# The modulation's ninth and eleventh chunk: products with the condition on GpSimd instead of TensorE

### What does this kernel compute?

```python
mod = jax.nn.silu(c) @ w_ada[l] + b_ada[l]           # [1, 1024] @ [1024, 6144]
sh1, sc1, g1, sh2, sc2, g2 = jnp.split(mod, 6, axis=-1)
u = modulate(rmsnorm(h, norm_mix_g[l]), sh1, sc1)    # xn * (1 + scale) + shift
...                                                  # u @ w_in, retention, sparse attention, u @ w_gate
h = h + g1[:, None, :] * ((ga * y_ret + gb * y_dsa) @ w_o[l])
u2 = modulate(rmsnorm(h, norm_ffn_g[l]), sh2, sc2)
h = h + g2[:, None, :] * hier_moe(u2, ...)
```

### What was edited?

For chunks 8 and 10, GpSimd scales each k-tile of the weights by its column of the condition (a per-partition scalar), in place, and adds the eight k-tiles in three steps (2048, 1024 and 512 elements) into `SN`. The product on TensorE and the copy on ScalarE fall away for them. The sum over the 128 partitions stays on TensorE: for chunk 8 four products of a 128x128 part of `SN` with four columns of ones take the place of the four transposes, and VectorE copies where it reduced; for chunk 10 the product with ones was there before. A chunk's buffers now count as used when GpSimd's last add is done. On GpSimd, chunk 8 stands between the two softmax scalings and ahead of the load of the retention's decay, chunk 10 behind the retention's variance.

```diff
--- before.py
+++ after.py
@@ -120,6 +120,7 @@
 LEVEL_AFTER = [0, 1, 3, 4, 6, 7, 9, 10, 11]
 
 ADA_COL = {6: 2, 7: 2, 8: 3, 9: 3}
+ADA_POOL = (8, 10)
 
 
 def piece_parts(I, i, r):
@@ -388,7 +389,7 @@
     S.dve_gather, S.dve_rows, S.dve_put = of("dve_gather"), of("dve_rows"), of("dve_put")
 
     S.pool_set, S.pool_head, S.pool_dsa = of("pool_set"), of("pool_head"), of("pool_dsa")
-    S.pool_ret, S.pool_res, S.pool_moe = of("pool_ret"), of("pool_res"), of("pool_moe")
+    S.pool_ret, S.pool_res, S.pool_moe, S.pool_ada = of("pool_ret"), of("pool_res"), of("pool_moe"), of("pool_ada")
     S.pool_hgrn, S.pool_moba = of("pool_hgrn"), of("pool_moba")
     return S
 
@@ -469,7 +470,13 @@
 
 
 def ada_used(S, j):
+    if j // 2 in ADA_POOL:
+        return S.pool_ada.at(j // 2, 7)
     return S.ada.at("p", j if j < 8 else j | 1)
+
+
+def ada_landed(S, j):
+    return S.ada_in[j % 4 if j < 8 else j % 2 if j < 20 else j - 16].at(j)
 
 
 def sp_program(sp, T, S, I, out):
@@ -617,6 +624,21 @@
     rope_add("rq", T.ZC[0])
     rope_add("rk", T.ZC[1])
 
+    def ada_sum(n):
+        q.wait_ge(*S.act_head.at("cs"))
+        lo, hi = ada_place(T, 2 * n), ada_place(T, 2 * n + 1)
+        for h, w in enumerate((lo, hi)):
+            q.wait_ge(*ada_landed(S, 2 * n + h))
+            for j in range(4):
+                pool.tensor_scalar(w[:, j, :], w[:, j, :], T.CS[:, 4 * h + j, 0:1], None, ALU.mult).then_inc(*S.pool_ada(n, "scaled"))
+        q.wait_ge(*S.pool_ada.at(n, "scaled"))
+        pool.tensor_tensor(lo, lo, hi, ALU.add).then_inc(*S.pool_ada(n, "four"))
+        q.wait_ge(*S.pool_ada.at(n, "four"))
+        pool.tensor_tensor(lo[:, 0:2, :], lo[:, 0:2, :], lo[:, 2:4, :], ALU.add).then_inc(*S.pool_ada(n, "two"))
+        q.wait_ge(*S.pool_ada.at(n, "two"))
+        q.wait_ge(*S.ada.at("s", n - 1))
+        pool.tensor_tensor(T.SN[:, :], lo[:, 0, :], lo[:, 1, :], ALU.add).then_inc(*S.pool_ada(n, 7))
+
     def scale(tt):
 
         Lv = logit_view(T, tt)
@@ -625,6 +647,7 @@
             pool.tensor_scalar(Lv[:, h, :], Lv[:, h, :], st[:, 80 + 8 * tt + h:81 + 8 * tt + h], None, ALU.mult).then_inc(*S.pool_dsa("scaled", tt, h))
 
     scale(0)
+    ada_sum(8)
     q.wait_ge(*S.dve_dsa.at("logit", 1, 1, 1))
     pool.dma_start(T.BI[:, :], I["decay"]).then_inc(*S.decay_in(0))
     scale(1)
@@ -639,6 +662,7 @@
     q.wait_ge(*S.pool_ret.at("var"))
     pool.tensor_tensor(rs, rs, T.mhalf[:, 0:16].rearrange("p (t h) -> p t h", t=2), ALU.pow).then_inc(*S.pool_ret("rstd"))
 
+    ada_sum(10)
     q.wait_ge(*S.act_sq.at(0, 1))
     pool.tensor_scalar(st[:, 8:10], st[:, 480:482], 1e-6, None, ALU.add).then_inc(*S.pool_res("first half"))
     q.wait_ge(*S.pool_res.at("first half"))
@@ -757,7 +781,11 @@
         q.wait_ge(*copied)
         if m_free[1]:
             q.wait_ge(*m_free[1])
-        if n in ADA_COL:
+        if n in ADA_COL and n in ADA_POOL:
+            q.wait_ge(*S.pool_set.at("ones"))
+            for j in range(4):
+                r = pe.matmul(PM[1][:, 4 * j:4 * j + 4], sn[:, 128 * j:128 * j + 128], T.ones[:, 0:4], start=True, stop=True)
+        elif n in ADA_COL:
             for j in range(4):
                 r = pe.transpose(PM[1][:, 128 * j:128 * j + 128], sn[:, 128 * j:128 * j + 128], ident)
         else:
@@ -784,7 +812,7 @@
         m_free[0] = S.act_ada.at(i)
 
     def ada_spread(i):
-        ada_sum(i, T.SN[:, :], S.act_ada.at(i))
+        ada_sum(i, T.SN[:, :], S.pool_ada.at(i, 7) if i in ADA_POOL else S.act_ada.at(i))
 
 
     def att_logits(done, name, tt, g, qT, kT, ready):
@@ -972,7 +1000,6 @@
     logits(1, 1)
     uses("rg1", 2, 3, A, u)
     ada_spread(7)
-    ada_product(8)
     uses("rg1", 3, 4, A, u)
     chunk_freed("rg1", S.act_gate.at("rg1", 0), S.act_gate.at("rg1", 1))
     uses("ga0", 0, 3, A, u)
@@ -1084,7 +1111,6 @@
 
     uses("wo0", 0, 2, A, merged)
     m_cols("M", ("ro0", "ro1"), 4)
-    ada_product(10)
     m_cols("M", ("ro0", "ro1"), 6)
     uses("wo0", 2, 4, A, merged)
     chunk_freed("wo0", S.dve_res.at("gained", 0, 0), S.dve_res.at("gained", 0, 1))
@@ -1711,7 +1737,6 @@
     gate_silu(S.act_gate, "rg0", lambda tt: T.RGS[:, tt, 0:512], roped)
     his_to(AT["ga0", 2])
     exps(S.act_dsa, S.dve_dsa, 1)
-    ada_copy(8)
     his_to(AT["ga0", 3])
     gate_silu(S.act_gate, "rg1", lambda tt: T.RGS[:, tt, 512:1024], roped)
     his_to(AT["ga1", 2])
@@ -1754,7 +1779,6 @@
     his(2)
     cols("M", 4, T.Ah)
     his(1)
-    ada_copy(10)
     cols("M", 6, T.Ah)
     his(2)
 
@@ -2040,6 +2064,9 @@
             dve.tensor_reduce(T.mcols[:, 0:2, 2 * n:2 * n + 2], v, AX.X, ALU.add).then_inc(*S.dve_ada(n))
         elif n in ADA_COL:
             m, c = ADA_COL[n], 4 * (n % 2)
+            if n in ADA_POOL:
+                dve.tensor_copy(T.mcols[:, m, c:c + 4], T.PM[1][:, 0:16:4]).then_inc(*S.dve_ada(n))
+                return
             v = T.PM[1][:, :].rearrange("p (j g c) -> p j g c", j=4, g=4)[:, :, :, 0]
             dve.tensor_reduce(T.mcols[:, m, c:c + 4], v, AX.X, ALU.add).then_inc(*S.dve_ada(n))
         else:
```

### Where does the old version spend its time?

One profiled execution on the slowest core, in us unless ns is written; L12 is line 12 of the kernel. 1 busy time (PEld: TensorE's weight loads), 2 busy tenths in 40 slices (PEclk: granted clock), 3 DMA queues, 4 the chain that ended last, 5 costly groups with the idle time before them and its releaser, 6 DMA issues.

```text
span 682.6 us, 10431 instructions
## 1 busy us (share of the span) xinstructions
PE 661.7 (97%) x4082; PEld 467.6 (68%) x4082; DVE 466.9 (68%) x835; ACT 355.7 (52%) x568; POOL 66.7 (10%) x74
## 2 busy tenths in 40 slices
PE   3999999999999999999999999989999999999997
PEld 1887666767788887763323332678888897888886
DVE  1546898754569776486686657788997675747764
ACT  2344522665534535456676767477334576744341
POOL 1003120305002000000000002010006210300000
PEclk9999999999999999999999999999999999999999
DMA  9999688939734896779999999635445754555531
GB/s 283 356 275 384 220 296 321 341 141 382 258 95 153 289 331 207 223 241 341 350 372 350 350 367 368 200 109 165 128 127 153 216 184 154 159 166 192 165 121 61
DMA packets 107711, 163.74 MB, mean 240 GB/s; under 512 B 9616, under 2 KB 52461, under 8 KB 107534
## 3 DMA queue, kind: packets, MB, share of 16 engines
q1 hardware_dynamic: 105758, 155.18, 68.9%
q0 software_dynamic: 1904, 7.90, 3.3%
HBM read 161.98 MB, written 1.08 MB: 239 GB/s over the span
## 4 chain that ended last, share of the span: by engine, by line
PE 85%; DVE 7%; ACT 2%; DMA 2%; SPq 2%; POOL 1%; issue 1%; DVEq 0%; ACTq 0%; POOLq 0%
PE p L684 18%; PE p L1207 18%; PE p L686 17%; PE p L685 17%; PE p L753 2%; DMA s_raw<-in_w_in_dram 2%; PE p L1376 2%; PE p L742 2%; DVE s_rawr L1998 2%; PE p L799 1%; POOL s_L L625 1%; PE p L1185 1%; PE p L811 1%; DVE s_PP L2109 1%; PE p L765 1%
## 5 line engine op out<-in xcount | busy, mean ns | idle before, releaser
L1546 ACT ACTIVATE s_hi<-s_raw 128x1024 fp32r<-128x1024 f32 x142 | 147.0, 1056 | 112.9 <-PE p L686 53.1
L1998 DVE TENSOR_TENSOR s_rawr<-s_raw,s_hi 128x1024 fp32r<-128x1024 f32 x142 | 174.9, 1247 | 38.0 <-ACT s_hi L1546 37.8
L684 PE MATMUL p<-s_hi,s_Ah 128*128 128x512 f32 (+1 forms) x384 | 154.1, 401 | 0.6 <-DVE s_Al L2017 0.3
L686 PE MATMUL p<-s_hi,s_Al 128*128 128x512 f32 (+1 forms) x384 | 148.3, 386 | 0.0
L685 PE MATMUL p<-s_rawr,s_Ah 128*128 128x512 f32 (+1 forms) x384 | 148.1, 386 | 0.0
L684 PEld LDWEIGHTS p<-s_hi,s_Ah 128*128 128x128 f32 x384 | 72.2, 188 | 26.2 <-issue 7.2
L686 PEld LDWEIGHTS p<-s_hi,s_Al 128*128 128x128 f32 x384 | 72.1, 188 | 15.2
L685 PEld LDWEIGHTS p<-s_rawr,s_Ah 128*128 128x128 f32 x384 | 72.3, 188 | 12.7
L1207 PE MATMUL p<-s_put,s_XG 128*32 128x512 f32 x256 | 54.2, 592 | 0.0
L684 PE MATMUL p<-s_Ah,s_hi 128*128 128x256 f32 x160 | 46.5, 291 | 3.3 <-DVE s_rawr L1998 1.6
L685 PE MATMUL p<-s_Al,s_hi 128*128 128x256 f32 x160 | 45.2, 283 | 0.0
(11 more groups left out here) (423 smaller groups left out, 1093.1 us busy)
## 6 DMA issues: line engine op xcount, KB each, us to landing
s_raw<-in_w_in_dram SPq DMA_DIRECT2D x80, 512.0 KB, 4.6
s_WX<-in_w_exp_down_dram SPq DMA_DIRECT2D x13, 1024.0 KB, 10.0
s_GS<-in_w_ada_dram SPq DMA_DIRECT2D x12, 1024.0 KB, 7.5
s_WX<-in_w_exp_gate_dram SPq DMA_DIRECT2D x24, 512.0 KB, 7.5
s_WX<-in_w_exp_up_dram SPq DMA_DIRECT2D x24, 512.0 KB, 8.7
s_raw<-in_w_gate_dram SPq DMA_DIRECT2D x16, 512.0 KB, 9.5
s_GS<-in_w_ada_dram SPq DMA_DIRECT2D x8, 512.0 KB, 8.8
s_raw<-in_w_ret_out_dram SPq DMA_DIRECT2D x8, 512.0 KB, 3.6
```

Source lines behind the costliest of these rows:

```text
L684: pe.matmul(o, xh, wh, start=start, stop=False)
L686: return pe.matmul(o, xl, wh, start=False, stop=stop)
L1546: act.activation(high_place(T, i), raw_place(T, i), ACT.Copy).then_inc(*S.hi(i))
L1998: dve.tensor_tensor(low_place(T, i), raw_place(T, i), high_place(T, i).bitcast(F32), ALU.subtract).then_inc(*S.lo_dve(i))
```

### How long did it take before?

| | before |
|---|---|
| time, median of 3 | 683.76 us (683.71 to 683.98) |
| profiled execution, own time | 683.94 us |
| profiled execution, span | 682.6 us |
| PE (TensorE matmul) busy | 661.7 us, 97% |
| DVE (VectorE) busy | 466.9 us, 68% |
| ACT (ScalarE) busy | 355.7 us, 52% |
| POOL (GpSimd) busy | 66.7 us, 10% |
| DMA, mean | 240 GB/s |
| granted TensorE clock | full speed in all 40 slices |

### What did the forecast say?

TensorE was taken as the bound, busy 661.7 of 682.6 us. A 3.2 us loss at the ninth chunk less a 1.9 us gain at the eleventh gave +1.3 us, near 685.1 us, range 681.2 to 688.0.

### Faster or slower?

New time over old: 1.0127, so slower.

| | after | before |
|---|---|---|
| time, median of 4 | 692.18 us (691.64 to 694.41) | 683.87 us (683.71 to 684.01) |
| ratio, 95% interval | 1.0127 (1.0114 to 1.0139) | |
| profiled execution, span | 690.3 us | 682.6 us |
| PE busy | 662.1 us, 96% | 661.7 us, 97% |
| DVE busy | 474.0 us, 69% | 466.9 us, 68% |

The change costs 8.3 us (692.18 - 683.87). TensorE has 28 matmuls fewer and is busy as long as before, partly because some of its matmuls run at half clock; GpSimd works 47 us more.

A forecast was written before the change was run, and what follows sets the result against it.

The forecast's parts named there:

- 3.2 us of loss at the ninth chunk: Ninth chunk: late gate weights and decay load make it lose about 3.2 us against before rather than gain 1.9.
- 1.9 us of gain at the eleventh: Eleventh chunk: weights land some 14 us before use, so taking its product off TensorE gains 1.9 us.
- The mechanism at the ninth chunk: Ninth chunk: buffers come free only when GpSimd's sum is ready, near 153.5 us, delaying tenth-chunk loads and gate weights behind.
- the term for the late issue: SyncE's queue at the tenth chunk's loads, issued at 151.08 us before: moves by 2.5 us.
- The multiplications: GpSimd's eight multiplications of 128x512: estimated 1.1 us each, 9 us, from those of 256 at 0.92 us.
- The adds: GpSimd's adds of 2048, 1024 and 512 elements: 9 to 11 us, from an add of 512 at 1.57 us.
- its way past 687 us: Ninth chunk: VectorE's traffic slows the adds, sum ends at 156 us or later, second softmax scaling slips; no separate chance.
- The decay's load: Held on GpSimd behind the sum, it shares transfers with SyncE's queue, for another 1 to 2 us.
- the 0.6 us that the piece had to spare before: First gate piece: TensorE used it at 165.24 us, only some 0.6 us after its low part.
- its ideal of 3.8 us less: Ninth and eleventh chunks: both products of 16 small matmuls leave TensorE, ideally 3.8 us less.
- its way to 680.2 us: Long GpSimd adds cost less per element, sum done by 150 us, no late transfer, both products gained; no separate chance.
- A rival that fell: Follow-up rival, 164 to 171 us: half clock is a large part of the loss; busy TensorE saves 2.5 to 3 us.

### Why was the prediction wrong?

The direction was right, the size was not: 685.1 us was forecast, with a top of 688.0, and 692.18 us were measured. The forecast took 3.2 us of loss at the ninth chunk, less 1.9 us of gain at the eleventh. Alone, the ninth chunk on GpSimd costs 7.1 us and the eleventh 1.6: the first was 3.9 us short, the second 3.5.

**The main cause.** GpSimd frees the two 1 MB buffers of the ninth chunk at 156.2 us, where the product on TensorE freed them at 151.0. The tenth chunk's loads wait for these buffers, and SyncE issues in order, so the gate piece behind them waits as well. The load of the decay stands behind the same sum on GpSimd, and the DMA engines move 3 GB/s from 150 to 156 us instead of 381. The piece lands 7.0 us later and TensorE begins it 6.4 us later. With the ninth chunk alone on GpSimd the kernel takes 691.21 us against 684.1; with the same work on GpSimd and the tenth chunk's weights in buffers of their own it takes 684.14. The buffers are 7.1 of the 8.3 us; the decay's share below lies inside these 7.1, since the decay is as late in that run and does no such harm once the weights are there.

**The mechanism at the ninth chunk was forecast; the term for the late issue was half of what came.** The multiplications were taken as 1.1 us each, from those of 256 elements (0.92 us); a line through those of 128 and 256 elements (0.82 and 0.92 us) gives the same. They took 1.70 us each, 13.6 us for eight instead of 9, and the shortest single one still 1.56; two short forms were no measure of a longer one. The adds were forecast well in sum, 9 to 11 us against 9.3 (4.62 + 3.33 + 1.30). So the sum ended at 156.2 us and not at 153.5, and the issue of the loads moved by 5.1 us and not by 2.5. The forecast had a sum that ends at 156 us as its way past 687 us, but from adds slowed by VectorE; the adds were not, and with all eight multiplications at the shortest 1.56 us the sum would have ended only 1.1 us earlier. The decay's load, which stands behind the sum on GpSimd, was to take 1 to 2 us more: the time from issue to use on ScalarE grew from 11.17 to 13.07 us, and with the decay issued behind the second softmax scaling instead the kernel takes 690.38 us, 1.8 us less. That term held. Together, 5.1 us of later issue and 1.9 of longer loading, less the 0.6 us that the piece had to spare before, make the 6.4 us.

**The ninth chunk's product is no gain either.** The forecast's sum did not use it, but its ideal of 3.8 us less and its way to 680.2 us did, at 1.9 us. It is gone even with the tenth chunk's weights in buffers of their own: 684.14 us against 684.1. GpSimd's add of 2048 elements holds a VectorE operation of 8 columns for 2.10 us instead of 0.17, which delays the exponentials and a high part behind them (0.6 us of wait on TensorE). The fold and the attention transposes close by take 1.2 us more than before; part of that is a wait for the second softmax scaling, which takes GpSimd 10.57 us in that run instead of 7.25.

**The eleventh chunk was forecast to gain 1.9 us, and it loses.** This is a step that failed in its mechanism. The forecast asked only whether its data would be in time, and it was: the sum was ready at 266.4 us and used at 277.4. What was not asked was what stands right around the product on TensorE. Alone, this chunk on GpSimd makes 685.67 us against 684.1. Two things are in it. GpSimd's long adds run while VectorE adds the merged branches, and VectorE's operations with two SBUF inputs take 3.58 us instead of 1.23 and 2.17 instead of 0.69; TensorE waits 1.67 us for them in that run. With these two adds cut down to 16 elements (most of the sum left out) the kernel takes 683.21 us. And the product had filled the time that ScalarE and VectorE need for the merged columns: without it TensorE waits 1.07 us for them, so that only 0.9 of the 1.9 us is left as gain.

The Trainium skill has this hold in "SBUF — State Buffer", section "Who interferes with whom": a VectorE instruction with two inputs in SBUF contends with a GpSimd instruction that reads SBUF, and the second one blocks until the first is done, while one with at most one SBUF input does not, unless it runs in a mode that uses both ports. The trace agrees: 3.58 us for the low part that met the add of 2048, 0.67 us against 0.68 for the operations with one input in PSUM. The same page of the Trainium skill counts `tensor_scalar` among the operations that can enter such a mode; the 2.10 us of the 8-column one agree. The Trainium skill's "GPSIMD Engine Reference", section 3.1, gives 4497 ns for a two-input add of 2048 fp32; here it took 4.62 us.

**A rival that fell.** TensorE's granted clock drops to 0.50, the lower level of 1.2 GHz, after its wait of 3.6 us, and from 165 to 171 us all its rows take about twice as long. It looks like 2 to 3 us of loss. With 30 transposes put into TensorE's wait the clock stays at 1.00, the rows are short, and the gate piece begins at 171.90 us instead of 171.63: TensorE waits for the piece's low part, ready at 171.6 us in the changed kernel. That kernel takes 693.68 us, 1.5 us more than the changed one, but at the eleventh chunk the two are level within 0.1 us (267.08 against 266.98); the rest arises where its clock falls to 0.85, between 270 and 280 us, and why it falls there is open.

The two chunks alone add up to 8.7 us (7.1 + 1.6), together they cost 8.3.

### What carries over to other kernels?

Before work goes to a slow engine, ask when that engine lets go of its inputs, not when its result is wanted: a result that was ready 4.5 us before its use cost 7 us here, since the next load in an in-order queue waited for the buffer. Look also at what the removed work was filling; on a full engine an operation between a transpose and its consumer can be half free. And price a long GpSimd operation by what VectorE does beside it, above all operations with two SBUF inputs on the critical path.

### What did the runs show of the hardware?

- A GpSimd multiplication by a per-partition scalar of 128x512 fp32 took at best 1.56 us, more than the add of two tensors of that size (1.30 us). The groups of GpSimd, changed kernel, by form:

```profile
L633 POOL TENSOR_SCALAR s_GS<-s_GS,s_CS 128x512 f32<-128x512 f32 x8 | 13.6, 1716 | 0.0
L633 POOL TENSOR_SCALAR s_L<-s_L,s_CS 128x512 f32<-128x512 f32 x4 | 8.3, 2085 | 0.0
L640 POOL TENSOR_TENSOR s_SN<-s_GS 128x512 f32<-128x512 f32 x1 | 1.3, 1301 | 0.1
```

- The same multiplication took 2.08 us in the mean at the eleventh chunk, where VectorE made low parts all along, and 1.72 at the ninth. The eleventh chunk's add of 2048, which began at 256.16 us while a low part ran on VectorE until 256.87, took 5.19 us instead of 4.62. Both fit a hold that works the other way as well; no run here separates it.
- GpSimd's add holds even a VectorE operation of 8 columns: 2.10 us instead of 0.17. A VectorE reduction of 2048 elements, with one input, ran under the same add at 2.29 us, as before.
